# Hybrid mLSTM/HGRN2 block on 8 cores: stacked gate weights, sums on the vector engine, rows spread by DMA, a reordered step list and a shared last scaling

## The chip, the cores and the metric

The kernel runs on the 8 cores of one Trainium2 chip, one program for all of them. A core's TensorE is called PE here, its weight loads PEld, VectorE DVE, ScalarE ACT, GpSimd POOL, and SP is the engine that issues most of the DMA. The metric is the device time in microseconds of the slowest core. There is no exchange between cores: each core owns 128 of the 1024 tokens and recomputes what it needs of the others.

## The reference

One encoder layer on x (1, 1024, 1024) with a memory of 256 tokens. Cut to what is computed:

```python
z = rmsnorm(x, norm_mix_g);  proj = z @ w_in           # 4 kinds of mLSTM columns, 5 of HGRN2, 2 merge gates
qk = silu(dwconv(ml_qk));  gates = ml_g + ml_gate_b    # 16 gate columns: 2 directions x (input, forget) x 4 heads
h = mlstm_scan(q, k, v, i, log_sigmoid(f)) + flip(mlstm_scan(flip(...)))
#   hc = num / max(|den|, exp(-m_t)),  den = sum(sc) + w_inter * (q . n_state)
y_m = head_rmsnorm(h, ml_norm_g) * sigmoid(ml_o)
y_h = head_rmsnorm(hgrn2_scan(...) + flip(...), hg_norm_g) * silu(hg_g)
x = x + (sigmoid(gate_m) * (y_m @ w_branch_m) + sigmoid(gate_h) * (y_h @ w_branch_h)) @ w_out
x = x + cross_attention(rmsnorm(x, norm_x_g), rmsnorm(mem, norm_mem_g))      # 4 heads, 256 memory tokens
u = rmsnorm(x, norm_ffn_g);  up = u @ w_up
x = x + (gelu(dwconv(up[:, :2816])) * up[:, 2816:]) @ w_down
return rmsnorm(x, norm_final_g)
```

## The kernel before, in words

All of it is one list of steps, `STEPS`, and each engine walks through this list in the same order. A step is a tuple such as `("KX", 2, 0)`; PE does its matmuls into one of four PSUM pairs of banks (`PAIR`, the step's number modulo 4, before the FFN), and DVE and ACT drain it and release the pair. `AT[step]` is the step's number, `pe_done` counts finished steps. Engines that are late in their own list make PE wait, either for data or for a free pair.

Projections over all 1024 tokens use a split precision: an operand is divided into a high part (`zhi`, `whi`) by ACT and a low part (`zlo`, `wlo`) by DVE, and the product is three fp32r matmuls, hi*hi, hi*lo and lo*hi. Matmuls on the core's own window of 130 tokens (`WIN`) are plain fp32. In the trace one plain fp32 matmul shows as two PE records, one fp32r matmul as one.

- **Start.** `WARM` = 14 matmuls of `ones` on `ones`. Then the step `gate`: 16 gate columns, padded to 128, over 1024 tokens, for each of 8 slabs k of x as 2 x 3 matmuls of 512 columns; behind each k from 1 to 6 comes one twelve-matmul part of the first value projection `("Vn", 0, 0)` (`value_parts`). x arrives in 8 DMAs; ACT makes `zhi` and the square `sq`, DVE makes `zlo` (`low(k)`) and adds the squares (`add_squares`). `ssq` first does four parts of `("Vn", 0, 1)` and then sums the squares over partitions with two 512-column fp32 matmuls; `norms` turns them into 1/rms (`rs`). `rcol` does half of the K projection and then turns `rs` into columns with 8 one-column matmuls.
- **Gate rows.** ACT copies the gate rows from PSUM to `grow`, DVE scales them, ACT takes the logarithm of the sigmoid in step `("Vn", 0, 1)`, and DVE makes decays, running sums and weights from them (`gate_decays`, `gate_sums`, `gate_weights`), ahead of the first K convolution.
- **Stage 1.** For each of 4 pairs of heads: V, K, the two forget projections, I, transposes, and the states `Kst` and `HGst`. Before `Kst` DVE clears one PSUM bank (`clear`).
- **Window.** The HGRN2 levels `hL` 0 to 6, with Q, O, HG and the steps `mb` as fillers between them. The six `mb` steps spread rows of `rowr` (one row for each direction and head) over 128 partitions: a matmul with the selector `sel`, 24 in all. `mSA` and `mN` are the mLSTM window: `mN` makes, for each head and direction, two numerator blocks and one denominator block, each from three matmuls (`E` with the values or with `ones`, and two with the state `Cst` and `qw`). DVE then does the division. `ho` is the HGRN2 output, `msq` and `hsq` are head norms (column sums by a matmul with `ones`).
- **Merge and attention.** `MG` (8 gate panels), `BM`, `BH`, `OUT`, the mem norm `ssm` (a sum over 8 tiles by 8 matmuls with `ones`), `KX`, `VX`, the x norms `n2` and `n3` (8 matmuls with `ones` each), `QX`, scores `xsA/xsB`, `xtA/xtB`, `xa`, `OX`.
- **FFN.** 11 rounds of `UA`, `UG` and `DN`; `DN` accumulates x's new value in one PSUM pair. `DN 10`, the last, first adds the residual x2 by 8 matmuls with `ident` (its name in the trace is cut to `x`). Its weights are split into `whx`/`wlx`, which hold two halves, and so the splits of `DN 10` wait for the matmuls of `DN 9`. Then ACT squares both halves of the row with a sum, ACT makes the root, DVE the reciprocal and `y = psum * 1/rms * gain` in two halves, and ACT issues both output DMAs.

The weights come in 1 MB panels through a ring of three, later four, slots in the order of the steps; SP issues each when the slot's last reader is done. `FREED_BY` says behind which step a half is split.

The lines that the prediction touches, as they are before:

```python
STEPS += [("KX", 0, 0), ("n2",)] + [("KX", j, c) for j in range(4) for c in range(2) if j + c] + [("VX", 0), ("VX", 1)]
...
                        if k == 2:
                            pe.wait_ge(hi_done, 1)
                        pe.wait_ge(z_hi, k + 1)
                        for b in range(2):
                            mm(o[b], hi[:, k], zhi[:, k, t[b]], k == 0, False)
                        pe.wait_ge(z_lo, k + 1)
                        for b in range(2):
                            mm(o[b], hi[:, k], zlo[:, k, t[b]], False, False)
                        pe.wait_ge(*((gate_lo, 1) if k < 2 else (lo_done, 1)))
                        for b in range(2):
                            ins = mm(o[b], lo[:, k], zhi[:, k, t[b]], False, k == KT - 1)
```

## Time and profile before

| | us |
|---|---|
| median of 3 timed runs (lowest, highest) | 865.79 (865.47, 866.51) |
| the profiled execution, device time | 864.07 |
| its span, slowest core (all cores 860.1 to 862.3) | 862.3 |
| PE busy in that span | 843.4 (98%) |
| DVE, ACT, POOL busy | 411.2, 288.7, 16.4 |
| mean DMA rate | 138 GB/s |

The times of the rows are those of the slowest core, in us from its first instruction. A time is read as start, then length; "x28" is the number of records that were merged. A row of PE overlaps its successor by its drain, so what a matmul costs is the distance from one start to the next.

### The profile page before, as it was taken

The page shows a single profiled execution, that of the slowest core. Times are in us where ns is not written, and L with a number is a line of the kernel's source. Part 1 is how long each engine was busy: PE and PEld are TensorE (multiplying, and loading weights), DVE is VectorE, ACT ScalarE, POOL GpSimd, SP SyncE. Part 2 cuts the span into 40 slices and gives each one's busy share as a digit, 9 for nine tenths or more (in the row PEclk, how much of TensorE's full clock was granted, in tenths as well). Part 3 has the DMA queues.
Part 4 walks back from the last instruction along what each step waited for, and adds up shares of the span by engine and source line. Part 5 has one row for each costly group of instructions (what it writes and reads, how often), then busy time and mean ns, then how long its engine had stood idle before and what let it go on. Part 6 is the DMA issues. An engine that isn't in the chain of part 4 may idle for free.

```text
span 862.3 us, 15086 instructions; the slowest of 8 cores (860.1 to 862.3 us)
## 1 busy us (share of the span) xinstructions
PE 843.4 (98%) x6348; PEld 801.8 (93%) x6348; DVE 411.2 (48%) x710; ACT 288.7 (33%) x475; POOL 16.4 (2%) x37
## 2 busy tenths in 40 slices
PE   5999999999999999999999999999999999999996
PEld 5888999989999899998999999999999998999995
DVE  4779751174411744117431777562525322465664
ACT  5672442235322153221522341051304333322333
POOL 0000000000000000000003000000000000000000
PEclk9999999999999999999999999899999999999998
DMA  8600321002210022100215865129897582999980
GB/s 249 191 35 0 107 90 50 1 2 93 104 50 1 1 99 98 50 1 1 106 42 166 271 216 190 50 81 288 252 291 245 188 245 58 311 341 340 336 276 25
DMA packets 19904, 119.38 MB, mean 138 GB/s; under 512 B 3674, under 2 KB 4314, under 8 KB 6398
## 3 DMA queue, kind: packets, MB, share of 16 engines
q1 hardware_dynamic: 18456, 115.76, 40.9%
q0 software_dynamic: 944, 2.13, 0.8%
q8 instruction: 51, 0.84, 0.4%
q10 hardware_dynamic: 438, 0.53, 0.2%
q14 instruction: 15, 0.12, 0.1%
HBM read 117.87 MB, written 0.52 MB: 137 GB/s over the span
## 4 chain that ended last, share of the span: by engine, by line
PE 90%; DVE 5%; ACT 2%; issue 2%; DMA 0%; DVEq 0%; ACTq 0%; POOL 0%
PE ps L498 84%; PE ps L591 4%; PE ps L596 2%; DVE wlo L1371 0%; ACT whi L922 0%; DMA hT<-in_key_mask 0%; DVE wlx L1371 0%; DVE kcv L1562 0%; DVE kcv L1564 0%; DVE grow L1497 0%; ACT grow L999 0%; ACT whx L922 0%; DVE kwn L1671 0%; DVE kpre L1544 0%; DVE gtmp L1397 0%
## 5 line engine op out<-in xcount | busy, mean ns | idle before, releaser
L498 PE MATMUL ps<-whi,zhi 128*128 128x256 f32 (+1 forms) x608 | 174.0, 286 | 0.0
L498 PE MATMUL ps<-wlo,zhi 128*128 128x256 f32 (+1 forms) x608 | 172.0, 283 | 0.0
L498 PE MATMUL ps<-whi,zlo 128*128 128x256 f32 (+1 forms) x608 | 172.0, 283 | 0.0
L498 PEld LDWEIGHTS ps<-wlo,zhi 128*128 128x128 f32 x608 | 116.6, 192 | 0.6 <-issue 0.2
L498 PEld LDWEIGHTS ps<-whi,zhi 128*128 128x128 f32 x608 | 116.6, 192 | 0.7 <-issue 0.2
L498 PEld LDWEIGHTS ps<-whi,zlo 128*128 128x128 f32 x608 | 116.6, 192 | 0.0
L1371 DVE TENSOR_TENSOR wlo<-raw,whi 128x1024 fp32r<-128x1024 f32 x40 | 48.6, 1224 | 137.0 <-ACT whi L922 136.8
L498 PE MATMUL ps<-zw,raw 128*128 128x130 f32 (+1 forms) x864 | 100.1, 275 | 0.0
L498 PEld LDWEIGHTS ps<-zw,raw 128*128 128x128 f32 x864 | 98.5, 191 | 0.3
L498 PE MATMUL ps<-zhi,whi 128*128 128x512 f32 x208 | 80.3, 392 | 0.0
L498 PE MATMUL ps<-zhi,wlo 128*128 128x512 f32 x208 | 79.7, 390 | 0.0
L498 PE MATMUL ps<-zlo,whi 128*128 128x512 f32 x208 | 79.7, 389 | 0.0
L498 PE MATMUL ps<-u,raw 128*128 128x128 f32 (+1 forms) x608 | 69.9, 274 | 0.0
L498 PEld LDWEIGHTS ps<-u,raw 128*128 128x128 f32 x608 | 69.2, 191 | 0.3
L922 ACT ACTIVATE whi<-raw 128x1024 fp32r<-128x1024 f32 x40 | 42.0, 1058 | 66.8 <-PE ps L498 63.7
L965 ACT ACTIVATE nat<-ps,rcol 128x256 f32<-128x256 f32 x56 | 22.2, 476 | 75.1 <-PE ps L498 74.7
L498 PEld LDWEIGHTS ps<-zhi,wlo 128*128 128x128 f32 x208 | 39.0, 188 | 8.3
L498 PEld LDWEIGHTS ps<-zlo,whi 128*128 128x128 f32 x208 | 39.1, 188 | 7.9
L498 PEld LDWEIGHTS ps<-zhi,whi 128*128 128x128 f32 x208 | 38.6, 188 | 7.3
L591 PE MATMUL ps<-nat,kwn 128*128 128x257 f32 (+1 forms) x224 | 38.4, 328 | 0.6 <-DVE ps L1642 0.6
L591 PEld LDWEIGHTS ps<-nat,kwn 128*128 128x128 f32 x224 | 33.7, 191 | 4.0 <-issue 1.1
L1371 DVE TENSOR_TENSOR wlx<-rawd,whx 128x1024 fp32r<-128x1024 f32 x22 | 26.8, 1225 | 7.7 <-ACT whx L922 7.7
(373 smaller groups left out, 1290.3 us busy)
## 6 DMA issues: line engine op xcount, KB each, us to landing
raw<-in_w_UG SPq DMA_DIRECT2D x11, 1024.0 KB, 10.4
rawd<-in_w_DN SPq DMA_DIRECT2D x11, 1024.0 KB, 9.0
raw<-in_w_MG SPq DMA_DIRECT2D x6, 1024.0 KB, 5.9
raw_late<-in_w_UA SPq DMA_DIRECT2D x6, 1024.0 KB, 10.5
raw<-in_w_UA SPq DMA_DIRECT2D x5, 1024.0 KB, 10.5
xall<-in_x_all SPq DMA_DIRECT2D x8, 512.5 KB, 12.4
raw<-in_w_K SPq DMA_DIRECT2D x4, 1024.0 KB, 4.7
raw<-in_w_B SPq DMA_DIRECT2D x4, 1024.0 KB, 7.6
```

The source lines that it names most:

```text
L498: return pe.matmul(o, l, r, start=start, stop=stop)
L591: ins = pe.matmul(o, key(i), value(i), start=i == 0, stop=i == CHUNKS - 1, skip_group_check=True)
L596: return pe.transpose(o, i, ident[0:k, 0:k])
L922: A_(half_part(whi, w, j, h), half_raw(w, j, h), ACT.Copy).then_inc(hi_done, 1)
L965: line.free(A_(nat[:, c, 0:HD] if c < CHUNKS else (vA, iA)[v][:, heads], src, ACT.Copy, scale=rcol[:, c:c + 1]))
L1371: TT(half_part(wlo, w, j, h), half_raw(w, j, h), half_part(whi, w, j, h), ALU.subtract).then_inc(lo_done, 1)
```

## The change

- **Gate weights stacked.** The low part of the gate weights no longer has a tile of its own: its 4 columns per group stand beside the 4 high ones in the same 128-column tile, 4 columns further. Two matmuls of 512 columns per slab half then give hi*z and lo*z in different rows. ACT copies 40 rows instead of 36, POOL moves the low rows to the high ones' partitions by 2 DMAs and adds them (36 x 2048).
- **Start.** `WARM` is 4. At k = 1 the first parts of both value steps are done together, first all that need only the high weights (`first_value_parts`). The step `ssq` keeps one part of `("Vn", 0, 1)`; two move behind it. DVE adds squares in between the low parts. `rcol` transposes one row of `rs`, and the half K projection goes back behind it. The logarithm of the gates moves on ACT behind `("Vn", 0, 0)`'s eviction, which no longer waits for `zw`.
- **Rows by DMA.** `mb` leaves the list of steps. POOL writes the rows of `rowr` to DRAM (6 DMAs) during stage 1 and reads them back spread over 128 partitions into `E`, `qw` and `em` (3 DMAs, about 520 KB each, in pieces of 520 or 524 bytes). Their DVE and ACT work hangs on other steps (`ROW_WORK`).
- **Sums on DVE.** The state part of the denominator (`denominator_terms`, 16 three-operand instructions of 130 columns), the pair sums ahead of `msq`, the mem squares ahead of `ssm` (8 tiles to 1) and the x squares ahead of `n2` and `n3` (8 tiles to 2). The mem square moves on ACT from `ssm` to `MG 4`.
- **Fillers.** `HG 2` stands ahead of `hT`, `HG 3` ahead of `mN 3`, `MG 0` ahead of `msq`, `n2` behind both `KX 0`, `VX 1` behind `QX`. `u` for the attention is made at `KX 2` and `KX 3`, four tiles each, where it was eight at `KX 0`. DVE clears the first `Kst` bank before it weights the second keys.
- **The end.** The residual goes into PSUM at `n3`. `whd`/`wld` hold the weights of odd `DN`, and the splits of `DN 10` move to `DN 8`. y is multiplied by the gain first, then by 1/rms, one half on ACT and one on DVE; SP issues one of the two output DMAs.

```diff
-WARM = 14
+WARM = 4
...
-          ("mc",), ("O", 1), ("mb", 0, 0), ("hL", 3), ("O", 2), ("mb", 0, 1), ("hL", 4), ("O", 3), ("mb", 2, 0), ("mb", 2, 1), ("hL", 5),
...
+          ("mc",), ("O", 1), ("hL", 3), ("O", 2), ("hL", 4), ("O", 3), ("hL", 5), ("HG", 0), ("hL", 6), ("mSA",), ("HG", 1), ("hXA",), ("hXB",), ("HG", 2), ("hT",), ("hx",), ("mN", 0), ("mN", 1),
+          ("mN", 2), ("HG", 3), ("mN", 3), ("ho", 0), ("ho", 1), ("MG", 0), ("msq",), ("hsq", 0), ("hsq", 1)]
...
+ROW_WORK = {("O", 1): [(0, 0)], ("O", 2): [(0, 1)], ("hL", 6): [(1, 0)], ("mSA",): [(1, 1)]}
...
+            def first_value_parts():
+
+                pe.wait_ge(hi_done, HALF_NO[("V", 0, 0)] + 1)
+                hi, lo = [half_part(t, "V", 0, 0)[:, 0] for t in (whi, wlo)]
+                outs = [(pair_of(AT[("Vn", 0, i)])[:, c * BC:(c + 1) * BC], slice((4 * i + c) * P, (4 * i + c + 1) * P), c) for i in range(2) for c in range(4)]
+                for o, t, c in outs:
+                    mm(o, zhi[:, 0, t], hi, c % 2 == 0, False)
+                    mm(o, zlo[:, 0, t], hi, False, False)
+                pe.wait_ge(lo_done, HALF_NO[("V", 0, 0)] + 1)
+                for o, t, c in outs:
+                    mm(o, zhi[:, 0, t], lo, False, False)
...
+                        pe.wait_ge(*((gate_lo, k + 1) if k < 2 else (lo_done, 1)))
                         pe.wait_ge(z_hi, k + 1)
                         for b in range(2):
-                            mm(o[b], hi[:, k], zhi[:, k, t[b]], k == 0, False)
+                            mm(o[b], both[:, k], zhi[:, k, t[b]], k == 0, False)
                         pe.wait_ge(z_lo, k + 1)
                         for b in range(2):
-                            mm(o[b], hi[:, k], zlo[:, k, t[b]], False, False)
-                        pe.wait_ge(*((gate_lo, 1) if k < 2 else (lo_done, 1)))
-                        for b in range(2):
-                            ins = mm(o[b], lo[:, k], zhi[:, k, t[b]], False, k == KT - 1)
-                        if 0 < k < KT - 1:
+                            ins = mm(o[b], both[:, k], zlo[:, k, t[b]], False, k == KT - 1)
+                        if k == 1:
+                            first_value_parts()
...
+                    pe.wait_ge(den_in, 2 * (j + 1))
+                    for d in range(2):
+                        ins = mm(two(n, 3 * WIN)[:, d, 2 * WIN:3 * WIN], ones[:], den_terms[:, d, j], True, True)
...
-                    pe.wait_ge(mem_sq, 1)
-                    for k in range(KT):
-                        ins = mm(pair_of(n)[:, 0:M], ones[:], Kx[:, k], k == 0, k == KT - 1)
-                    return ins
+                    pe.wait_ge(mem_sums, 1)
+                    return mm(pair_of(n)[:, 0:M], ones[:], Kx[:, 0], True, True)
...
+            for r in (0, BWD):
+                pool.dma_start(grow_low[r:r + ML_HEADS], grow_both[r + ML_HEADS:r + 2 * ML_HEADS, :, 0:SEQ]).then_inc(g_low, 16)
+            pool.wait_ge(g_low, 32)
+            pool.tensor_tensor(grow[:, :, 0:SEQ], grow[:, :, 0:SEQ], grow_low, ALU.add).then_inc(g_sum, 1)
...
+            pool.wait_ge(pe_done, AT[("Q", 1)] + 1)
+            pool.dma_start(E[:].rearrange("p d h t -> p (d h) t"), spread(0, WIN)).then_inc(e_in, 16)
...
+            def denominator_terms(h):
+
+                for d in range(2):
+                    line.free(STT(den_terms[:, d, h], qw[:, d, 2 * h], Cst[:, h, d, 0, HD:HD + 1], E[:, d, h], ALU.mult, ALU.add))
+                dve.wait_ge(dve_line, line.n)
+                for d in range(2):
+                    STT(den_terms[:, d, h], qw[:, d, 2 * h + 1], Cst[:, h, d, 1, HD:HD + 1], den_terms[:, d, h], ALU.mult, ALU.add).then_inc(den_in, 1)
...
+                elif (kind, *a) == ("MG", 0):
+                    dve.wait_ge(m_sq, 1)
+                    pairs = ym[:].rearrange("p (h i) t -> p i h t", i=2)
+                    TT(pairs[:, 0], pairs[:, 0], pairs[:, 1], ALU.add).then_inc(m_sums, 1)
```

Three places in the order of instructions. First DVE at the start, where the slabs' low parts (`zlo`), the split of the first value weights (`wlo<-raw,whi`) and the sums of squares (`rs`) follow one another. Before:

```order
L1459 SCALAR_TENSOR_TENSOR zlo<-xall,col,zhi 128x1024
L1452 ISA [waits z_hi,x_ld3]
L1459 SCALAR_TENSOR_TENSOR zlo<-xall,col,zhi 128x1024
L1371 TENSOR_TENSOR wlo<-raw,whi 128x1024 [waits hi_done]
L1452 ISA [waits z_hi,x_ld4]
L1459 SCALAR_TENSOR_TENSOR zlo<-xall,col,zhi 128x1024
L1464 TENSOR_TENSOR rs<-sq 128x1024 [waits sq_done]
```

The same place now:

```order
L1503 ISA [waits z_hi,x_ld3]
L1510 SCALAR_TENSOR_TENSOR zlo<-xall,col,zhi 128x1024
L1515 TENSOR_TENSOR rs<-sq 128x1024 [waits sq_done]
L1422 TENSOR_TENSOR wlo<-raw,whi 128x1024 [waits hi_done,sq_used]
L1515 TENSOR_TENSOR rs<-rs,sq 128x1024 [waits sq_done]
L1503 ISA [waits z_hi,x_ld4,sq_used]
L1510 SCALAR_TENSOR_TENSOR zlo<-xall,col,zhi 128x1024
L1515 TENSOR_TENSOR rs<-rs,sq 128x1024 [waits sq_done]
```

Sums of squares now stand between the low parts; the last three of seven stay behind the last low part, where there were six. Second, PE at the first mLSTM head of the window (`mN 0`), with `hx` ahead of it. Before:

```order
L498 MATMUL ps<-hgx,ones 128x16
L498 MATMUL ps<-qkx,ones 128x8 x2
L498 MATMUL ps<-E,vA 128x130
L498 MATMUL ps<-qw,Cst 128x130 x2
L498 MATMUL ps<-E,vA 128x130
L498 MATMUL ps<-qw,Cst 128x130 x2
L498 MATMUL ps<-E,ones 128x130
L498 MATMUL ps<-qw,Cst 128x130 x2
```

The whole of it now, where `X` is the tile that holds DVE's denominator terms:

```order
L515 MATMUL ps<-hgx,ones 128x16
L515 MATMUL ps<-qkx,ones 128x8 x2
L515 MATMUL ps<-E,vA 128x130
L515 MATMUL ps<-qw,Cst 128x130 x2
L515 MATMUL ps<-E,vA 128x130
L515 MATMUL ps<-qw,Cst 128x130 x2
L515 MATMUL ps<-E,vA 128x130
L515 MATMUL ps<-qw,Cst 128x130 x2
L515 MATMUL ps<-E,vA 128x130
L515 MATMUL ps<-qw,Cst 128x130 x2
L515 MATMUL ps<-X,ones 128x130 x2
```

A head's 18 matmuls are 14, and its last two wait for DVE. Third, DVE between `hx` and the second head. Before, and then now:

```order
L1739 TENSOR_TENSOR mht<-eh,ps 128x4 x2
L1744 TENSOR_TENSOR mht<-hT,mht 128x4x2 x2
L1827 TENSOR_TENSOR ps<-ps,mht 128x2x3
L1828 TENSOR_TENSOR dm<-ps,em 128x260
L1829 SCALAR_TENSOR_TENSOR dm<-ps,dm 128x260
L1830 RECIPROCAL rec<-dm 128x260
```

```order
L1819 TENSOR_TENSOR mht<-hT,mht 128x4x2 x2
L1706 SCALAR_TENSOR_TENSOR X<-qw,Cst,E 128x130 x2
L1709 SCALAR_TENSOR_TENSOR X<-qw,Cst,X 128x130 x2
L1706 SCALAR_TENSOR_TENSOR X<-qw,Cst,E 128x130 x2
L1709 SCALAR_TENSOR_TENSOR X<-qw,Cst,X 128x130 x2
L1894 TENSOR_TENSOR ps<-ps,mht 128x2x3
L1895 TENSOR_TENSOR dm<-ps,em 128x260
L1896 SCALAR_TENSOR_TENSOR dm<-ps,dm 128x260
L1897 RECIPROCAL rec<-dm 128x260
```

Eight of the sixteen new DVE instructions stand between `hx` and the first head's division, and eight more between the first and the second head's.

## Rows read from the trace of the kernel before

**Rows 1.** The page: PE's busy time and the DMA share in 40 slices.

```profile
PE 843.4 (98%) x6348; PEld 801.8 (93%) x6348; DVE 411.2 (48%) x710; ACT 288.7 (33%) x475; POOL 16.4 (2%) x37
...
DMA  8600321002210022100215865129897582999980
```

**Rows 2.** What PE waited for: us in all, times, longest us.

```profile
PE ps L498 <- issue: 10.3, 4, 8.8
```

**Rows 3.** Timeline, 8.8 to 42 us: start us, us, engine, line, what.

```profile
8.82 6.13 PE L498 MATMUL ps<-ones 128*128 128x128 f32 x28 [8.82 <-issue]
...
10.41 1.28 DVE L1459 SCALAR_TENSOR_TENSOR zlo<-xall,col,zhi 128x1024 fp32r<-128x1024 f32 x1 [4.97 <-ACT zhi L1035]
...
30.60 7.51 DVE L1464 TENSOR_TENSOR rs<-rs,sq 128x1024 f32<-128x1024 f32 x6
...
40.20 1.88 PE L498 MATMUL ps<-rs,ones 128*128 128x512 f32 x4
```

**Rows 4.** Timeline, 22 to 23.3 us, PE: a gate pair and what follows.

```profile
22.71 0.62 PE L498 MATMUL ps<-zhi,wlo 128*128 128x512 f32 x2
23.16 0.28 PE L498 MATMUL ps<-whi,zhi 128*128 128x256 f32 x1
```

**Rows 5.** Timeline, 52 to 59 us: the gates' logarithm on ACT, the norm columns on PE.

```profile
52.19 1.16 ACT L996 ACTIVATE gtmp<-grow,gbias 36x1025 f32<-36x1025 f32 x1 [5.55 <-DVE grow L1498]
...
56.01 1.84 PE L498 MATMUL ps<-ident,rs 128*128 128x1 f32 x16
...
57.84 1.06 ACT L1003 ACTIVATE gtmp<-gtmp 36x1025 f32<-36x1025 f32 x1
```

**Rows 6.** Timeline: three starts on PE that came late.

```profile
104.53 0.89 PE L591 MATMUL ps<-nat,kwn 128*128 128x257 f32 x3 [0.65 <-DVE ps L1642]
...
660.65 0.36 PE L498 MATMUL ps<-mhi,whx 128*128 128x256 f32 x1 [0.50 <-issue]
...
702.20 3.69 PE L498 MATMUL ps<-Kx,qx 128*128 128x256 f32 x16 [0.52 <-issue]
```

**Rows 7.** Groups by shape, PE: the row-spreading matmuls (busy us, mean ns).

```profile
L498 PE MATMUL ps<-rows,Xf 36*128 36x130 f32 x32 | 4.4, 282 | 0.0
...
L498 PE MATMUL ps<-rows,Xf 36*128 36x131 f32 x16 | 2.1, 277 | 0.0
```

**Rows 8.** Timeline, 543.6 to 544.4 us, PE: one denominator's three matmuls.

```profile
543.66 0.40 PE L498 MATMUL ps<-E,ones 128*128 128x130 f32 x2
543.90 0.61 PE L498 MATMUL ps<-qw,Cst 128*128 128x130 f32 x4
544.35 0.39 PE L498 MATMUL ps<-E,vA 128*128 128x130 f32 x2
```

**Rows 9.** Timeline, 610 to 614 us, PE: the column sums over mem's 8 tiles.

```profile
610.27 3.62 PE L498 MATMUL ps<-Kx,ones 128*128 128x256 f32 x16
```

**Rows 10.** DVE: a 130-column three-operand group; first and last row of one head.

```profile
L1580 DVE SCALAR_TENSOR_TENSOR qT<-qk_in,col,qT 128x130 f32<-128x130 f32 x6 | 2.1, 355 | 0.2
...
546.62 0.17 DVE L1827 TENSOR_TENSOR ps<-ps,mht 128x6 f32<-128x6 f32 x1 [4.81 <-issue]
...
550.48 0.43 DVE L1835 TENSOR_TENSOR tot<-hpart 128x260 f32<-128x260 f32 x1
```

**Rows 11.** Timeline, 849 to 862 us: the end, all engines.

```profile
849.77 1.95 PE L498 MATMUL ps<-ident,x 128*128 128x128 f32 x16
...
852.50 0.47 PE L498 MATMUL ps<-whx,hhi 128*128 128x512 f32 x1 [0.78 <-DVE wlx L1371]
...
855.55 0.60 ACT L1263 ACTIVATE y<-ps 128x512 f32<-128x512 f32 x1 [0.70 <-PE ps L498]
...
857.77 1.41 DVE L1937 SCALAR_TENSOR_TENSOR y<-ps,fin,gfin 128x512 f32<-128x512 f32 x2
...
858.55 1.00 ACTq L1269 DMA_DIRECT2D out_rows<-y  x2
```

**Rows 12.** DMA issues: KB each, us from issue to landing.

```profile
xw<-in_x_win POOLq DMA_DIRECT2D x1, 528.0 KB, 5.3
```

More of the change, by code:

```diff
@@ L145, in half_before @@
 def half_before(w, j, h):
+    if w == "DN" and j:
+        return ("DN", j - 2, h) if j > 1 else None
     i = HALF_NO[(w, j, h)]
@@ L602, in step @@
                 if kind == "gate":
-                    pe.wait_ge(gate_hi, 1)
-                    hi, lo = half_part(whi, "gate", 0, 0), half_part(wlo, "gate", 0, 0)
+                    both = half_part(whi, "gate", 0, 0)
                     o = [two(n, HALF)[:, b] for b in range(2)]
@@ L1158, in step @@
                     release(n, o_gate if kind == "O" else m_gate, j + 1)
+                    if (kind, j) == ("MG", 4):
+                        act.wait_ge(xm_ld, 16)
+                        act.wait_ge(y_m, 1)
+                        act.wait_ge(y_h, 1)
+                        A_(Kx[:], xm[:], ACT.Square).then_inc(mem_sq, 1)
                 elif kind == "mc":
@@ L1479, in _ @@
             low(3)
+            add_squares(1)
             split("V", 0, 1)
+            add_squares(2)
             low(4)
-            add_squares(1)
+            add_squares(3)
+            low(5)
+            low(6)
+            add_squares(4)
+            low(7)
             for k in range(5, KT):
-                low(k)
-            for k in range(2, KT):
                 add_squares(k)
@@ L1669, in step @@
                         dve.wait_ge(pe_done, AT[("HGst", j - 1, a[1])] + 1)
+                    elif a[1]:
+                        clear(AT[("Kst", 0, 0)], HD + 1)
                     src = pair_of(n)[:, 0:CHUNKS * P].rearrange("p (c n) -> p c n", n=P)
@@ L1678, in step @@
                     else:
-                        clear(AT[("Kst", j, 0)], HD + 1)
+                        clear(AT[("Kst", j, 0 if j else 1)], HD + 1)
                         window_conv(j)
@@ L1688, in step @@
                 elif kind == "Str":
-                    clear(AT[("Kst", j, 1)], HD + 1)
+                    if j:
+                        clear(AT[("Kst", j, 1)], HD + 1)
                     for h in range(2):
@@ new lines, in step @@
+                    if j == 0:
+                        dve.wait_ge(c_col, 1)
+                        dve.wait_ge(e_in, 16)
+                        line(TT(E[:, d], E[:, d], bc(ccol[:, BWD * d:BWD * d + ML_HEADS].rearrange("p (h o) -> p h o", o=1), [P, ML_HEADS, WIN]), ALU.add))
+                        dve.wait_ge(late_ld, 32)
+                        line(TT(E[:, d], E[:, d], view(cmask, d * WIN, [0, ML_HEADS], [1, WIN]), ALU.min))
+                        dve.sem_inc(e_arg, 1)
+                        return
```

278 lines of the change are left out of this document (158 added, 120 removed), and 2 rows, old and new, of the table STAGE1.

## The prediction

> **What bounds the kernel now.** I read the page first. PE is busy for 843.4 of 862.3 us, and the other engines for less than half of it [rows 1]. Then who PE waited for: the view names four stretches of 10.3 us together, of which 8.8 us is the time before the first matmul [rows 2]. So the time is a sum of matmuls with a head and a tail, and a part of the change is worth what it takes off PE's list, less what it makes PE wait. I therefore priced each edit on PE by the distance from one start to the next, and then asked of every new wait whether DVE or a DMA is there in time. The sum is made against the profiled execution (864.07 us with a span of 862.3). The median of the timed runs, 865.79 us, stands 1.7 us above it, and the forecast is given on the median.
>
> **Start (term A).** Two 512-column fp32r matmuls take 0.45 us (22.71 to 23.16), so one takes 0.23 us and a 256-column one half of that, 0.12; a value part of twelve is 1.44 us [rows 4]. The gate step loses 16 of its 48 matmuls, which is 3.7 us. That is not what the start gains, because PE is then fed by DVE. In the trace the squares were all summed at 30.60 + 7.51 = 38.1 us, and PE came to the column sums only at 40.20 [rows 3]; PE was the late one. In the changed order PE has 32 gate matmuls (7.4 us) and eight value parts (11.5 us) ahead of the sums, 18.9 us after the first low part at 10.41 + 1.28 = 11.7 us [rows 3], if nothing starves it. DVE has the same work as before, in another order: three sums of 1.25 us (7.51 over 6) move ahead of the last low part, which pushes that part by some 0.6 us to 31.2, and three stay behind it. The squares are summed at about 31.2 + 3.8 = 35.0, and PE, which needs the last low part at 31.2, two gate pairs' worth of work (0.9) and one value part (1.4) after it, is there at 34.1. So the sums start at 35.0 in place of 40.2: 5.2 us earlier. Two value parts, 2.9 us, have moved behind them, which leaves 2.3. The eight norm columns took 1.84 us as pairs of fp32 records [rows 5]; as transposes, which show as one record each, I take half, a gain of 0.85 (bounds 0 and 1.8). **A = 3.1 us.**
>
> The warm-up speaks against this. The 28 records of `ones` take 6.13 us for 14 matmuls of 128 columns, 0.43 us each, where 130 columns take 0.23 later [rows 3, 8]: a pace of the lower level, 1.2 GHz. With 4 in place of 14 this stretch is 1.7 us long, PE then waits for slabs, and the first gate matmuls may run at half pace. It costs little while PE waits anyway: gate work of slabs 0 and 1 and the first value parts are 1.9 + 2.9 us, at half pace 9.6 us from 11.7 on with the waits between, so PE is behind by 2 us at slab 2 and has caught up at slab 4. The price if the slow pace lasts through slab 3 is another 3 us, and A is then near zero. The Trainium skill, "TensorE: Matmul & The Clock Gate", in its part on the clock gate, says that the array runs at half rate until it has been kept busy and that idling throttles it again. By that rule A would be smaller than 3.1, by what of slabs 2 and 3 runs slowly.
>
> The gate logarithm is one chain on ACT from 52.19 to 58.9, 6.7 us [rows 5]. It now starts behind `rcol` and an eviction. `rcol` ends at 35.0 + 1.8 + 2.9 + 2.9 + 5.8 + 0.9 = 49.3 us; with about 1.8 us of eviction the logarithm ends at 57.8, 1.1 us earlier, and the two splits that stood behind it now stand ahead of it, so that DVE starts its gate chain some 3 us earlier. POOL's two copies and its add have from about 37 us until DVE needs them near 46; nothing in the trace is like that add, and if it were 5 us late it would still be ahead of ACT's turn at 51. That bounds it to nothing.
>
> **First state (B).** `Kst` at 104.53 waited 0.65 us for DVE's clear [rows 6]. That clear now stands ahead of the weighting of the keys. **B = 0.65** (bounds 0 and 0.65).
>
> **Rows by DMA (C).** The 24 selector matmuls show 4.4 + 2.1 = 6.5 us [rows 7], less some 0.1 us of overlap behind each of four groups: **C = 6.1.** What replaces them must be in time. The nearest DMA is POOL's `xw`, 528 KB in 5.3 us [rows 12]. The first copy is issued behind `Q 1` and needed behind `O 1`, some 16 us later by the places of these steps; the second and third have more. On DVE the PSUM reads become SBUF reads of the same width. So no cost; the bound from above is in the rivals.
>
> **Denominators (D).** Three matmuls of 130 columns take 0.69 us (543.66 to 544.35), 0.22 to 0.23 each [rows 8]. Two directions, four heads: 24 of them become 8. **D = 3.6.**
>
> **Column sums (E).** `ssm`: eight 256-column matmuls take 3.62 us [rows 9], seven go: 3.0. `n2`: six fp32 matmuls at 0.22 go: 1.3. `msq`: four go: 0.9. **E = 5.2.** `n2` stands behind both `KX 0` halves, and DVE's three sums fit under the second. The mem sums are made under `MG 4` to `MG 7`, with more than 10 us to spare.
>
> **Small waits (F).** The starts at 660.65 and 702.20 came 0.5 us late each [rows 6]. The first is `KX`, held while DVE made eight tiles of `u`; the second is the scores right behind `QX 3`. Four tiles at a time and `VX 1` between them cover both, and one more such wait at `VX 1` goes: **F = 1.4** (bounds 0 and 1.6).
>
> **`n3` (G).** It loses six matmuls (1.3) but gets the eight residual ones, 1.8 us, and then waits for the last of DVE's sums: the x2 add, ACT's square, two sums of some 0.45 us, about 2.4 us behind `OX 3`, against 1.8 of matmuls. **G = -1.05.**
>
> **The end (H, I).** The residual starts at 849.77 and the last `DN` at 852.50, held by the split of its weights [rows 11]. Both go: **H = 2.7.** Behind the last matmul at about 855.5 the trace has the square, the root and the small DVE chain, then two DVE halves of 0.7 us one after the other from 857.77 [rows 11], and two DMA issues on one queue. Now the gain is multiplied during the root, both scalings run side by side, and each has its own queue: the second half is ready some 0.8 us earlier. **I = 0.8** (bounds 0.3 and 1.2).
>
> **New waits (J).** One head's division takes DVE 4.3 us (546.62 to 550.9); one term costs about 0.3 us by the 355 ns of the group with the same form [rows 10], so four for a head are 1.25 with their wait. Counted from the start of `mN 0`: DVE has the terms of heads 0 and 1 at 2.2 and 3.4 us, PE needs them at 2.7 and 5.8. DVE then does head 0 until 7.7 and the terms of heads 2 and 3 until 10.2; PE needs the third at 8.9, where DVE has it at 9.0. DVE ends the fourth head at 24.2 (with 1.0 for `HG 3`), ACT squares 1.1 us, DVE adds pairs 0.7: `msq` can start at 26.1. PE has 14 x 0.22 for each of four heads, `HG 3`, 24 matmuls of `ho` and `MG 0`: 25.0. **J = -1.35** (bounds 0 and -4). Queued behind this wait are `hsq` and the rest of `MG`; `y_m` and `y_h` are needed seven panels (25 us) later.
>
> The sum is 3.1 + 0.65 + 6.1 + 3.6 + 5.2 + 1.4 - 1.05 + 2.7 + 0.8 - 1.35 = 21.1 us. 864.07 - 21.1 = 843.0 for the profiled execution, and 865.79 - 21.1 = **844.7 us** on the median. With every bound at its good end (A 4, J 0, G -0.5, I 1.2) it is 841.5. With A at 0.5, J at -4, B, F at 0 it is 852, and not all of these come together.
>
> **Rivals.**
> 1. *The start gives nothing*: half pace through slab 3, or POOL's add late. For it speaks the warm-up's own pace [rows 3], against it that DVE's last low part, not PE, sets 31.2. Price 3.1: 847.8 us.
> 2. *DVE becomes the bound in the window.* If a term costs its full 0.36 us with a wait each, and the weighting of `qw` runs late, DVE is 2 us further behind at the fourth head, and `ho` waits too: J = -4, 847.4 us. For it speaks that DVE has 17.3 us of divisions on 25.0 us of PE; against, that the other DVE work there is under 2 us.
> 3. *Weight DMA takes back what the window gives.* DMA is at eight and nine tenths from `MG` on [rows 1], and the panels are asked for sooner. Against it: in the trace PE never waited for a panel, and the four-slot ring runs ahead. If `ssm`, `n2` and `KX` gains go back, 5.3 us: 850.0.
> 4. *Slower than before*: the row copies. They read DRAM in pieces of 520 bytes, 1024 for each copy, where `xw` has one run per partition; DVE waits for `e_in` in `O 1`, with the HGRN2 levels queued behind it, on which PE's `hL` waits. They decide once the first lands 16 + 21 = 37 us behind its issue, seven times `xw`'s 5.3 [rows 12]; from there the kernel is slower, at twelve times by 26 us (892). The Trainium skill, "DMA: Bandwidth & Descriptors", section "SWDGE vs HWDGE vs iDMA", adds that POOL writes such descriptors to SBUF and that DVE locks it out in its two-port mode. No row here shows a copy delayed so.
>
> **How the numbers follow.** The forecast has 0.62, rival 1 0.13, rival 2 0.10, rival 3 0.11, rival 4 0.04 with half of it beyond the point. Two in ten lie outside 841 to 851 at the most. A difference of 0.2% (1.7 us) is about what can be told from none. Faster 0.97, same 0.01, slower 0.02.
>
> **What would show it.** Right: the column sums on PE start at 35, the K halves at about 49, `Kst` 0 near 100.7; no selector matmul; `mN` heads of 14; PE waits of about 1 us at `msq` and half a microsecond at `n3`, none ahead of the last `DN`; PE busy near 823. Wrong: DVE waiting for the DMA of `E`, PE for `raw` in `MG` to `KX`, or matmuls at half pace beyond 20 us.

## The result, and the profile after

The changed kernel took 852.53 us in its profiled execution, against 864.07 before. The ratio to the kernel before is 0.985, 95% interval 0.983 to 0.988: some 12.7 us faster, where 21.1 were forecast. Its four timed runs were 852.5, 853.3, 871.3 and 869.3 us (median 861.3, before 865.6); in the last two, two and four of the cores ran at a mean granted clock of 0.96, which no core did in the two others, and the ratio leaves them out. The direction was right, the size was not, and the time lies outside the forecast range of 841 to 851 us.

The page of the slowest core, core 6 (span 850.6 us; the engines' busy time, and the DMA share in 40 slices, as in [rows 1]):

```profile
PE 824.6 (97%) x6178; PEld 782.4 (92%) x6178; DVE 424.1 (50%) x738; ACT 285.9 (34%) x473; POOL 28.9 (3%) x50
...
DMA  8700231001310014100122989238886551999990
```

PE's busy time fell by 18.8 us, near the forecast 823, while the span fell by 11.7. So PE waits more than before. The list of its waits on that core (us in all, times, longest us), against the single row of [rows 2]:

```profile
PE ps L515 <- issue: 9.5, 2, 9.0
PE ps L515 <- ACTq L1320: 3.7, 1, 3.7
PE ps L515 <- DVE zlo L1510: 2.7, 3, 1.7
PE ps L629 <- issue: 1.8, 1, 1.8
PE ps L515 <- DVE ym L1915: 0.8, 1, 0.8
PE ps L515 <- DVE nrm L1960: 0.3, 1, 0.3
PE ps L515 <- DVE X L1709: 0.2, 1, 0.2
```

The last three are the forecast waits (`msq`, `n3`, the denominators) at about their forecast size. The third, for DVE's low parts at the start, is what the forecast had set aside with "if nothing starves it". The second and the fourth were not forecast. The second stands inside `QX`; the chain of waits there, 640 to 700 us (start us, us, what):

```profile
640.00 29.59 PE ps L515 x249
669.59 0.02 issue
669.60 5.83 DMA raw<-in_w_VX
675.43 0.02 issue
675.46 1.06 ACT whx L947
676.51 0.28 ACT Kx L1221
676.79 0.02 issue
676.81 0.03 ACTq L1320
676.84 0.04 issue
676.88 23.18 PE ps L515 x160
```

PE does not wait for these weights. It waits for a PSUM pair that ACT has not emptied (that of `KX` 3,1, which `QX` 2 takes next), and ACT waits for the weights. ACT's own rows show why (timeline, start us, us):

```profile
660.33 1.07 ACT L947 ACTIVATE whx<-raw_late 128x1024 fp32r<-128x1024 f32 x1 [1.55 <-PE ps L515]
675.46 1.06 ACT L947 ACTIVATE whx<-raw 128x1024 fp32r<-128x1024 f32 x1 [14.06 <-DMA raw<-in_w_VX]
676.42 0.37 ACT L1221 ACTIVATE Kx<-ps 128x256 f32<-128x256 f32 x1
676.90 0.60 ACT L1225 ACTIVATE Vx<-ps 128x512 f32<-128x512 f32 x1
```

The split of `VX` 1's first half idles ACT for 14.06 us, and the evictions of the last `Kx`, of `Vx` and of `QX` 0 stand behind it. The change moved `VX` 1 behind `QX` 3 in the list of steps. Its panel moved with it, since panels are loaded in the order of the steps. Its split did not: `FREED_BY` hangs it where the half slot comes free, at `KX` 3,1 and `VX` 0. Three orders hold one operation, and only two of them moved.

What followed the wait is seen in the granted clock. One stretch, 672 to 684 us, on the core that ended first and the one that ended last (us, PE busy, PEclk, DMA share, GB/s):

```profile
core 1: us, PE busy (x), PEclk, DMA share, GB/s
...
672.00:684.00 12.00, 11.13 (x97) 1.00 0.59 211
...
core 6: us, PE busy (x), PEclk, DMA share, GB/s
...
672.00:684.00 12.00, 8.27 (x50) 0.72 0.45 170
```

Core 6 ran 6.8 us of this at 0.5, 1.2 GHz in place of 2.4; cores 0, 2, 4 and 7 ran 3.4 us at it; cores 1, 3 and 5 none. The kernel before never left full clock between 546 and 857 us on any core.

The third part of the shortfall lies in the gate rows. First DVE, then POOL on core 6 (timelines, 42 to 56 us), then the same two rows of DVE on core 4:

```profile
45.74 5.66 DVE L1483 SCALAR_TENSOR_TENSOR rs<-sq 128x1024 f32<-128x1024 f32 x1
51.56 2.29 DVE L1561 TENSOR_TENSOR grow<-grow,rs 36x2048 f32<-36x2048 f32 x1 [0.15 <-DVE rs L1483]
```

```profile
45.71 4.62 POOL L1360 TENSOR_TENSOR grow<-grow,Sst 36x2048 f32<-36x2048 f32 x1 [5.26 <-DMA Sst<-grow]
```

```profile
47.11 1.23 DVE L1483 SCALAR_TENSOR_TENSOR rs<-sq 128x1024 f32<-128x1024 f32 x1
52.85 2.29 DVE L1561 TENSOR_TENSOR grow<-grow,rs 36x2048 f32<-36x2048 f32 x1 [4.52 <-POOL grow L1360]
```

The root's last step takes DVE 1.23 us on core 4 and 5.66 us on core 6, where POOL's add had begun 0.03 us before it. Over the eight cores: on cores 2, 5 and 6 the add started first, this row takes 5.52 to 5.66 us, and PE waits 1.7 to 1.9 us at the norm columns (the fourth row of the list of waits). On the other five the row started first or had ended, it takes 1.23 us, and PE does not wait there; those five wait at 88 to 91 us instead, 1.6 to 2.0 us, for the end of DVE's chain of gate rows. Core 4, waits of PE from 80 to 100 us:

```profile
PE ps L515 <- DVEq L1760: 1.7, 1, 1.7
```

So each core pays once, at one place or the other. In either case the multiply of the gate rows starts only when the add, or the row that it held up, is over: at 51.56 and 52.85 us, where the kernel before (core 4) had it at:

```profile
49.61 2.29 DVE L1497 TENSOR_TENSOR grow<-grow,rs 36x2048 f32<-36x2048 f32 x1
```

### The profile page after: what moved, and what is told of

The parts are those of the page before. It is cut to its first block, busy times and chain, and to the rows that moved or that the text cites. A ratio compares the mean times of both kernels' runs of the same rounds, so it can differ in the third digit from the quotient of the medians.

```text
span 850.6 us, 14782 instructions; the slowest of 8 cores (843.8 to 850.6 us)
## 1 busy us (share of the span) xinstructions
PE 824.6 (97%) x6178; PEld 782.4 (92%) x6178; DVE 424.1 (50%) x738; ACT 285.9 (34%) x473; POOL 28.9 (3%) x50
## 4 chain that ended last, share of the span: by engine, by line
PE 91%; DVE 4%; DMA 2%; issue 1%; ACT 1%; SPq 0%; DVEq 0%; ACTq 0%
PE ps L515 85%; PE ps L624 4%; PE ps L629 2%; DMA xall<-in_x_all 1%; DVE rec L1897 1%; DMA raw<-in_w_VX 1%; DVE hpart L1899 0%; DVE rs L1515 0%; DVE X L1706 0%; DVE X L1709 0%; DVE tot L1902 0%; DVE dm L1895 0%; DVE dm L1896 0%; DVE zlo L1510 0%; ACT zhi L1061 0%
## 5 line engine op out<-in xcount | busy, mean ns | idle before, releaser
L515 PE MATMUL ps<-zw,raw 128*128 128x130 f32 (+1 forms) x864 | 102.3, 279 | 0.0
L515 PEld LDWEIGHTS ps<-zw,raw 128*128 128x128 f32 x864 | 100.7, 194 | 0.3
L515 PE MATMUL ps<-u,raw 128*128 128x128 f32 (+1 forms) x608 | 72.7, 281 | 3.7 <-ACTq L1320 3.7
L515 PEld LDWEIGHTS ps<-u,raw 128*128 128x128 f32 x608 | 71.9, 197 | 4.3 <-ACTq L1320 3.9
L515 PE MATMUL ps<-zhi,wlo 128*128 128x512 f32 x192 | 74.8, 389 | 0.0
L515 PEld LDWEIGHTS ps<-zhi,wlo 128*128 128x128 f32 x192 | 36.0, 188 | 7.6
L1422 DVE TENSOR_TENSOR wlx<-raw,whx 128x1024 fp32r<-128x1024 f32 x12 | 14.7, 1225 | 37.3 <-ACT whx L947 37.2
```

Source lines behind the costliest of these rows:

```text
L515: return pe.matmul(o, l, r, start=start, stop=stop)
L1422: TT(half_part(wlo, w, j, h), half_raw(w, j, h), half_part(whi, w, j, h), ALU.subtract).then_inc(lo_done, 1)
```

## By stretches

From the profiled executions, PE's start of a step to its start of a later one, median of eight cores:

| stretch | before | after | gained | forecast |
|---|---|---|---|---|
| start to `Kst` 0 | 104.7 | 104.0 | 0.7 | 3.75 (A, B) |
| `Kst` 0 to `mSA` | 425.0 | 417.6 | 7.4 | 6.1 (C) |
| `mSA` to `BM` 0 | 72.7 | 69.8 | 2.9 | 3.15 (D, part of E, J) |
| `BM` 0 to `KX` 0 | 46.4 | 43.8 | 2.6 | 3.0 (E, `ssm`) |
| `KX` 0 to `xsA` | 52.7 | 53.7 | -1.0 | 2.7 (E, `n2`; F) |
| `xsA` to `DN` 0 | 55.2 | 56.1 | -0.9 | -1.05 (G) |
| `DN` 0 to the last matmul | 97.75 | 94.95 | 2.8 | 2.7 (H) |
| last matmul to the end | 6.8 | 6.8 | 0.0 | 0.8 (I) |

Two rows miss by 3 us and more, the first and the fifth. The kernel's time is that of its slowest core, and there the fifth is worse: 56.1 us on core 6, 3.4 us more than before.

## The experiments

On the chips of the experiments a granted clock of 0.81 set in, in most profiles from 715 to 745 us on, on some cores earlier (from 468 us), on one chip in many short stretches. One such stretch adds 16 to 19 us to a core. So medians are compared between kernels that shared a chip, starts in a trace where its cores are at full clock, and the spans of single cores where their mean granted clock is alike.

**Late split.** One line is changed:

```
-_LATER = {("KX", 0): ("OUT", 2), **{("DN", i): ...
+_LATER = {("KX", 0): ("OUT", 2), ("VX", 1): ("QX", 2), **{("DN", i): ...
```

> The changed kernel, with one thing moved: ScalarE and VectorE split the two halves of VX 1 behind step QX 2, no longer behind KX 3,1 and VX 0. Main theory: in the changed kernel the split of VX 1 stands in ScalarE's order ahead of the copies out of Kx, Vx and QX 0, but its weights are only asked for at 669.60 us and land at 675.43, so PE waits 3.8 to 4.0 us inside QX (672.88 to 676.88 on core 6) on every core, and the granted clock falls to 0.5 behind that wait on five of eight cores (3.4 or 6.8 us, worth another 1.7 to 3.4 us there). With the split moved both should go: xsA starts 3.8 to 4.0 us earlier after QX 0 (22.5 to 23 us behind it on core 6, against 26.8), no clock of 0.5 between 670 and 690 us, and the time falls by 4 to 7 us, to 846 to 849 us. Rival A: the wait only moves, to the split of VX 1 before its own matmuls or to a weight panel of QX; then less than 1.5 us is gained. Rival B: the fall of the clock has nothing to do with the wait; then the cores with it keep it, and the slowest core gains 4 us at most.

**VX 1 ahead of QX.** The step goes back to its old place, and the exception of `VX` 2 too:

```
-... + [("VX", 0)]
-STEPS += [("QX", j) for j in range(4)] + [("VX", 1), ("xsA",), ...
+... + [("VX", 0), ("VX", 1)]
+STEPS += [("QX", j) for j in range(4)] + [("xsA",), ...
-_LATER = {("KX", 0): ("OUT", 2), **{...
+_LATER = {("KX", 0): ("OUT", 2), ("VX", 2): ("QX", 2), **{...
```

> The changed kernel with VX 1 put back ahead of QX 0, and the split of VX 2 behind QX 2, as in the kernel before; all else as changed. Main theory: the 3.9 us wait inside QX goes as it does with the later split, and what comes back is at most the short wait at xsA that the kernel before had there (0.5 us or so): 846.5 to 850 us, within 1 us of the other cure. Rival: the weights of QX, whose panels then load behind VX 1's, are late instead and the time stays within 1 us of the changed kernel's.

**Warm-up of 14.** `WARM = 4` becomes `WARM = 14`.

> The changed kernel with 14 warm-up matmuls as before, in place of 4; nothing else changed. The forecast's term A counted on the first gate matmul starting 4.2 us earlier with the 4. Theory one (data bound start): on core 6 the first slabs are then waited for between 24 and 26 us, and the clock falls to 0.5 there, so starting 3.7 us earlier gave the slowest core nearly nothing; with 14 the sums of squares start at 35.5 to 36.5 us on every core as with 4 on core 6, no core shows 0.5 before 60 us, and the time of the slowest core stays within 1 us of the changed kernel's (851.5 to 853.5). Theory two (issue bound start, as forecast): all of it comes 2 to 3 us later and the time rises to 854.5 to 856.

**The kernel before, with VX 1 moved and nothing else** (the edit of the second run, backwards).

> The kernel before with one part of the change alone: VX 1 behind QX 3, its splits where the rule then puts them (behind KX 3,1 and VX 0), and no exception for VX 2. Main theory: this part alone makes the wait inside QX of 3.8 to 4 us, and a clock of 0.5 behind it on some cores, so the time rises by 3 to 7 us over the kernel before, to 868.5 to 872.5 us. Rival: the wait needs the other parts (in the kernel before the weights have had more time to land, since PE is slower up to there), and the time stays within 1 us of the kernel before.

The four shared a chip. Their medians, 886.3, 886.4, 887.6 and 899.9 us beside 884.2 for the kernel before, are covered by the clock of 0.81, and no time follows from the medians of the first three. The stretch from `KX` 0 to `xsA` tells them apart on the cores at full clock there: 49.4 us with the late split, 50.6 with `VX` 1 ahead, 53.6 to 56.1 in the changed kernel with 14 warm-up matmuls, and 55.9 to 58.0 for the kernel before with the one step moved, against 52.7 without. So `VX` 1 behind `QX`, with its split moved too, is 1.2 us quicker than ahead of it: what the forecast saw in the move was there. In the kernel before, the step alone costs 3.2 to 5.3 us, and its trace (core 3) shows the same mechanism in a kernel that has no other part of the change; ACT's timeline:

```profile
690.20 1.06 ACT L922 ACTIVATE whx<-raw 128x1024 fp32r<-128x1024 f32 x1 [13.26 <-DMA raw<-in_w_VX]
```

Its ratio to the kernel before is 1.0045, interval 1.001 to 1.008, or 3.9 us slower. Cores of the same kind agree: at a mean granted clock of 0.98 and over their median span is 865.2 us against 861.2, at 0.955 to 0.98 it is 882.0 against 879.0. In that second kind the late split has 859.5 us, `VX` 1 ahead 860.7 and the 14 warm-up matmuls 864.8, where the changed kernel had 864.5 on the same chip later.

Of the expectations on the warm-up, theory one holds in what it says of the time, and fails in two of its signs. With 14 the sums of squares start at 34.5 to 37.9 us (expected 35.5 to 36.5), and three of eight cores show 0.5 before 60 us, where none was expected. Against theory two, the sums of squares start at 35.9 us and `Kst` 0 at 103.5 (medians of eight) with 14, and at 35.9 and 103.3 with the four of the late split, though the first gate matmul starts 3.6 us later.

With the late split the six cores that show 49.4 have no clock of 0.5 in 670 to 690 us, which speaks against rival B. The changed kernel and the late split were run side by side:

> The changed kernel itself, once more, beside the next one on the same chip. Expected: the same 3.0 to 4.0 us wait of PE inside QX in the trace, and a time about 1.5% under the kernel before on the same chip.

> The changed kernel with the split of VX 1 behind QX 2, beside the changed kernel on the same chip. Main theory: 4 to 7 us less than the changed kernel beside it (0.5 to 0.8%), so about 2.1% under the kernel before. Rival: the wait comes back elsewhere behind QX and the two are within 1.5 us.

Medians 869.72 and 863.46 us: 6.3 us less, inside the 4 to 7 expected. The changed kernel shows 0.5 behind the wait on six of eight cores, the late split on none, so both rivals are down, and its `KX` 0 to `xsA` is 49.4 us on all eight (changed: 53.0 to 56.4). The stretch of 672 to 684 us there, core 0 of the late split:

```profile
672.00:684.00 12.00, 12.00 (x103) 1.00 0.83 279
```

and ACT's timeline, with the split now behind the eviction of `QX` 2 and no idle time for weights:

```profile
674.15 0.39 ACT L1240 ACTIVATE qx<-ps 128x260 f32<-128x260 f32 x1 [3.19 <-PE ps L515]
674.72 2.01 ACT L947 ACTIVATE whx<-raw 128x1024 fp32r<-128x1024 f32 x2 [0.19 <-ACT qx L1240]
```

Its parts: on the three cores of the first profile that kept their clock the stretch took 52.3 to 53.2 us, 2.9 to 3.8 more than 49.4, which is the wait. With 3.4 us at 0.5 it took 53.7 to 54.3, with 6.8 us 56.1, so the slow clock adds some 1 and 3 us.

The second expectation failed in one point: against the kernel before, the ratios were 1.0065 (1.0044 to 1.0086) and 0.998 (0.997 to 0.999), not 0.985 and 0.979, though by the medians of all runs (879.72 us before) both are faster. The clock of 0.81 explains it, as far as the records go. Of the 136 core records of before under 900 us only 22 have such a stretch, of the changed kernel's 64 there are 54. Cores of the same kind compare as on the first chip (mean granted clock, median span, count):

| | 0.98 and over | 0.955 to 0.98 |
|---|---|---|
| before | 861.2 (114) | 878.0 (22) |
| changed | 847.7 (10) | 864.2 (54) |
| late split | 840.6 (4) | 859.2 (92) |

The changed kernel is 13.5 and 13.8 us ahead in either column, and the late split 5.0 to 7.1 more. But it falls into the second column more often, and on that chip this ate the whole gain of the changed kernel in the ratio. Why it does is not settled: the work is denser, but no run varied the density alone.

**On a third chip**, four kernels with the late split: as it is; with `WARM = 14`; with half of `K` 0's product put back ahead of the norm columns; and with `HG` 2 moved between `hXA` and `hXB`. The third edit:

```
 if kind == "rcol":
+    m = AT[("Kp", 0, 0)]
+    pe.wait_ge(free[PAIR[m]], TURN[m])
+    transposed(m, "K", 0, 0, (0,))
     pe.wait_ge(rs_done, 1)
...
-    return transposed(n, "K", j, a[1])
+    return transposed(n, "K", j, a[1], (0, 1) if j or a[1] else (1,))
```

> The same kernel as in the first run (changed, with the split of VX 1 behind QX 2), on another chip, since all kernels of that first chip ran their last 100 to 300 us at a granted clock of 0.81, which covers a difference of this size; the trace of that run already had no wait in QX. Main theory: 846 to 849 us, 4 to 7 us under the changed kernel, the slowest core's xsA at most 20.5 us behind its QX 0, and no clock of 0.5 between 670 and 690 us. Rival: the 4 us come back as another wait behind xsA, and the time stays above 850.5 us.

> The split of VX 1 behind QX 2, and 14 warm-up matmuls in place of 4. Theory one (the start waits for data): within 1 us of the kernel with 4, since the first slabs are waited for in the one and not in the other; the sums of squares start between 35 and 37 us in both on the slowest core. Theory two (as forecast in term A): the whole kernel is 2 to 3 us later with 14, 848 to 851 us.

> The split of VX 1 behind QX 2, and half of K 0's product back ahead of the norm columns, as in the kernel before. In the changed kernel PE waits 2.1 us ahead of the norm columns for the root of the sums of squares on most cores (48.7 to 50.7 us), for the transposes have nothing in front of them. Theory one: K's product covers that wait and nothing behind waits longer in return (the gate rows that come out of the columns are needed only at the decays, 33 us later), so 2 us less, 844 to 847 us. Theory two: the columns end 6.5 us later, the chain of the gate rows on ScalarE and VectorE is later by as much, and PE waits for it ahead of Kst 0 or at the decays: no gain, or up to 4 us slower.

> The split of VX 1 behind QX 2, and HG 2 between hXA and hXB in place of behind both, so that the 32 matmuls of one column each (4.8 us together) no longer stand in one piece. Both kernels so far show a granted clock of 0.5 for 3.4 or 6.8 us just behind that piece on nearly every core (528 to 538 us). Theory one: the low rate of work in the piece is what the clock answers to, the fall goes on most cores, and the time falls by 1.5 to 3 us to 844 to 847 us. Theory two: two pieces of 2.4 us bring it as well, or hT is then late, and the time stays within 0.5 us of the kernel without this edit.

Medians 916.34, 916.98, 919.01 and 915.31 us, and 935.1 for the kernel before; all ran with stretches of 0.81, so the absolute forecasts can't be judged, and only differences are read. PE does not wait in `QX` on any of the eight cores of the first. Fourteen warm-up matmuls cost 0.6 us: the start waits for data, theory one. On core 3 the four-matmul kernel waits 1.5 us for low parts up to 60 us and the other 0.4, and their `Kst` 0 start at 102.0 and 102.3 us, although the first gate matmul of the one starts 3.6 us earlier and the other ran at 0.81 from 24 to 39 us. (On cores 0 and 2 the kernel with 14 is 4 us later; there the clock fell to 0.5 at the start too.) `K` ahead of the norm columns costs 2.7 us, theory two: `Kst` 0 of cores 0 to 3 starts at 106.5 to 108.1 us in place of 101.3 to 102.6. The expectation was wrong in its premise: PE waits at the columns only where POOL's add starts first, on one to four of eight cores in the profiles of the first two chips, and not on cores 0 to 3 of this one. With the edit it waits behind them, for ACT's and DVE's work on the keys (core 3, 45 to 110 us):

```profile
PE ps L629 <- DVE kcv L1635: 1.4, 1, 1.4
PE ps L515 <- DVEq L1613: 1.3, 1, 1.3
PE ps L515 <- DVEq L1763: 1.0, 1, 1.0
```

These are 3.7 us, where the kernel as it is has one wait of 1.7 us there. The rest of that core's 4.5 us is 0.7 us at the sums of squares and a clock of 0.5 from 86.0 to 89.4 us.

`HG` 2 between the two pieces is 1.0 us quicker by the medians, but all of cores 0 to 3 still fall to 0.5 at 535 to 544 us. That does not support theory one; whether 1.0 us is more than the scatter (912.2 to 922.9 us) is open.

**Gate rows and msq.** Open was where the rest of term A went. The control is the late split; then DVE adds the low gate rows:

```
-            pool.wait_ge(g_low, 32)
-            pool.tensor_tensor(grow[:, :, 0:SEQ], grow[:, :, 0:SEQ], grow_low, ALU.add).then_inc(g_sum, 1)
...
-                dve.wait_ge(g_sum, 1)
+                dve.wait_ge(g_low, 32)
+                line(TT(grow[:, :, 0:SEQ], grow[:, :, 0:SEQ], grow_low, ALU.add))
```

and in the third also `("MG", 0), ("MG", 1), ("msq",)` for `("MG", 0), ("msq",)`.

> The changed kernel with the split of VX 1 behind QX 2, as the measure for the next two on the same chip. Expected: PE waits 2.0 us for VectorE at 88 to 90 us, with VectorE idle for 4.8 us up to 51.4 behind GpSimd's add of the low gate rows (4.60 us).

> As the control, but the low gate rows are added by VectorE right behind the root, in place of GpSimd. Main theory: term A of the forecast is held by the chain copy of the gate sums, DMA of the low rows (7.3 us), GpSimd's add (4.6 us), multiply, decays; PE waits for its end at 88 to 90 us. VectorE needs 2.3 us for the same add by its own multiply of the same shape, so the multiply starts 2.0 to 2.4 us earlier (49.0 in place of 51.4), the wait at 88 to 90 us goes and Kst 0 starts 1.5 to 2.2 us earlier; the time falls by 1.5 to 2.2 us against the control. Rival: the splits and sums that VectorE has behind it set that place in any case, or PE gets there earlier only to wait at Kst 0; then less than 0.7 us.

> As the one before, and msq behind MG 1 in place of behind MG 0. Main theory: PE's wait of 1.1 us (term J of the forecast) is covered by the 6 us of MG 1, so 0.9 to 1.1 us less than the one before. Rival: the wait moves to hsq or to BM 0, and the two agree within 0.4 us.

Medians 885.64, 883.40 and 883.39 us. The add on DVE gains 2.2 us by them, as expected, and 1.9 us by cores of the same kind (857.0 against 858.9 us, 0.955 to 0.98). Its rows (core 6, timeline):

```profile
45.87 2.29 DVE L1559 TENSOR_TENSOR grow<-grow,Sst 36x2048 f32<-36x2048 f32 x1 [0.15 <-DVE rs L1481]
48.19 2.29 DVE L1560 TENSOR_TENSOR grow<-grow,rs 36x2048 f32<-36x2048 f32 x1
```

The multiply starts at 48.19 us against 49.96 in the control, whose DVE idles 4.5 us up to there behind POOL's add (4.8 expected). The control's PE waits 1.4 to 1.7 us at 88 to 91 us on six cores (2.0 expected), with the edit 0.4. On every core the norm columns start 13.3 to 13.4 us behind the sums of squares, where the control has up to 15.4, and `Kst` 0 starts at 101.2 us (median of eight) against 103.2. With `msq` later its wait of 0.8 us is gone from the list, and `mSA` to `BM` 0 falls by 1.1 us for the same clock (67.0, 68.7 and 70.3 us with none, 3.4 and 6.8 us at 0.5, against 68.1, 69.8 and 71.4). The medians of the runs do not show these 1.1 us, and cores of the same kind show 0.4 (856.6 against 857.0), so their worth in the whole is open.

**All three together**, beside the changed kernel:

> The changed kernel, as the measure for the next one on the same chip: some 1.3 to 1.5% under the kernel before.

> The changed kernel with all three edits: split of VX 1 behind QX 2, add of the low gate rows on VectorE, msq behind MG 1. Main theory: the gains found one by one add up, 6.3 + 1.5 to 2.2 + 1.1 = 8.9 to 9.6 us less than the changed kernel beside it. Rival: the slowest core is set by falls of the clock at the start, which the edits don't touch, and the gain is 6 to 7 us.

Medians 886.71 and 861.26 us. Their distance is no measure of the edits, since in five of the six runs of the changed kernel two or more cores had more of the clock of 0.81; for the same reason its own expectation, 1.3 to 1.5% under the kernel before (881.99), is not met. Profiled the two took 871.28 and 860.91 us, 10.4 us less. The median of cores with one stretch of 0.81 is 864.5 for the changed kernel and 856.0 with the three edits, 8.5 us less, against 8.9 to 9.6 expected for the time and 6 to 7 by the rival. Against the kernel before on that chip the ratio is 0.976, interval 0.974 to 0.978. It is the fastest version of the study beside the kernel before on one chip, about 21 us under it. PE's list of waits on its slowest core:

```profile
PE ps L515 <- issue: 9.4, 2, 8.9
PE ps L515 <- DVE zlo L1508: 3.2, 4, 2.0
PE ps L515 <- DVEq L1759: 0.4, 1, 0.4
PE ps L515 <- DVE nrm L1959: 0.3, 1, 0.3
PE ps L515 <- DVE X L1708: 0.2, 1, 0.2
```

## Why the prediction was wrong, step by step

- **A, start, 3.1: failed.** The sums of squares started at 36.4 us (median) for the forecast 35.0, and the norm columns at 50.1 for 48.4. DVE's last low part ended at 32.0 us on core 6, for the forecast 31.2; 0.7 us of that was there before the first moved sum (fourth low part at 19.42 us, 18.71 before). A slip in the sum is without effect: 31.2 + 0.9 + 1.4 is 33.5, not 34.1, and 35.0 bound in either case. The step that failed is the sentence on POOL's add, "That bounds it to nothing". It counted the add as ready near 46 us. It begins there, since the DMA of the low rows lands at 43 to 47.5 us, and it takes 4.6 us where the same shape takes DVE 2.29. Then DVE's multiply, ACT's logarithm and DVE's decays follow in one chain, which reaches PE at 88 to 91 us. Rival 1 had named "POOL's add late"; it held 2 us of the start, as the run with the add on DVE shows. With that edit `Kst` 0 came 3.6 us earlier than in the kernel before, close to the 3.75 of A and B; 1.3 us of it is that its sums of squares started at 35.1 us and not at 36.4, as they do in other profiles of the changed kernel's start too (34.7 to 36.4). So the remaining 1 us is of the size by which profiles differ.
- The warm-up was weighed against the wrong bound. Four or fourteen differ by 0.6 us by the medians and 0.3 by cores of the same kind, since DVE's low parts set the pace. PE waited 1.7 us for one of them on core 6, and the clock fell to 0.5 at 27.2 us there, the forecast's own sign of being wrong. The rule of the Trainium skill that the prediction cites is borne out by that trace: idling was followed by half rate. With 14 matmuls the same wait was there (1.4 to 2.0 us on six of eight cores), and the clock fell behind it on two of them.
- The Trainium skill has both prices of that add. "GPSIMD Engine Reference", section "3.1 Elementwise — side-by-side cycle accounting", states 4497 ns for an fp32 add of 2048 columns and 2293 ns on DVE; the trace has 4.62 and 2.29 us and agrees. The Trainium skill, "SBUF — State Buffer", section "Who interferes with whom", states that a DVE instruction with two SBUF inputs and a GpSimd instruction that reads SBUF block each other, the one that starts first going on; the 5.66 us beside 1.23 agree.
- **B:** right with A, as far as the two can be told apart.
- **C, rows by DMA, 6.1:** right. From one start to the next the 24 selector matmuls had taken 6.1 us; the stretch gained 7.4, and the other 1.3 us lie between matmuls that did not change, without a cause shown. The first copy landed 12.9 to 14.3 us behind its issue, 2.4 to 2.7 times `xw`'s 5.3, and DVE needed it 7.0 to 8.3 us later, so it did not wait, and rival 4 fell.
- **D, E, J, the window:** right. 2.9 for 3.15, and `msq` waited 0.8 us (1.1 in all) for the forecast 1.1.
- **E, `ssm`:** right. The step takes 0.43 us from its first start to the next step's, where it took 3.45. The stretch gained 2.6; 0.35 us went in the `OUT` matmuls, and why is open.
- **F, small waits, 1.4: failed, the largest miss.** The step said that `VX` 1 between `QX` 3 and the scores covers a wait, and looked only at what PE would have to do. It did not ask where `VX` 1's split hangs, nor when its weights are asked for (669.60 us) against the place of the split in ACT's order (660 us). `KX` to `xsA` lost 1.0 us at the median and 3.4 on the slowest core; with the split moved it gains 3.3, more than the 2.7 forecast, so the waits that F named were there, and only the split was left out of the sum.
- **G, `n3`:** right, -0.9 for -1.05. **H:** right, 2.8 for 2.7.
- **I, the end, 0.8: failed.** The gain's second half is multiplied on DVE ahead of the small chain, not beside it. After (core 6, timeline):

```profile
844.09 0.60 ACT L1285 ACTIVATE y<-ps 128x512 f32<-128x512 f32 x1 [0.71 <-PE ps L515]
...
844.86 0.69 DVE L2020 TENSOR_TENSOR y<-ps,gfin 128x512 f32<-128x512 f32 x1 [0.33 <-ACTq L1286]
844.90 0.29 ACT L1288 ACTIVATE fin<-fin 128x1 f32<-128x1 f32 x1
...
846.47 0.49 DVE L2029 TENSOR_SCALAR y<-y,fin 128x512 f32<-128x512 f32 x1
```

  ACT has the root at 845.2, but DVE comes to its chain at 845.46, and scaling starts 2.38 us behind the square where it was 2.22 [rows 11]. Side by side the two halves take 0.73 us in place of 1.41, so y is ready 0.5 us earlier behind the square, for the 0.8 forecast. Nothing of it is left at the end of the span, which runs on for 0.79 us behind the landing of the last output DMA, where it was 0.43 before. With the add on DVE it is 0.43 again; why is open.
- Rivals 2 and 3 did not come: neither the window nor a panel made PE wait, except through the split. The forecast looked for PE waiting "for `raw` in `MG` to `KX`"; the load was late one stage further on and held PE through ACT.

In sum on the slowest core: about 6 us for `VX` 1 and its clock, 3 for the start, 2 of which are the gate rows', 0.8 for the end and 0.4 in `OUT`, less the 1 that the stretch of C gave more.

## What to carry to other kernels

A step that is moved has a place in several orders: PE's list, the order of the loads, and the place on each other engine where its operands are prepared. Ask of each whether it moves too, and compare the time at which the data land with the turn of the engine that reads them, for an engine that works in order holds back everything behind. An auxiliary operation on an idle engine is free only if it ends before its reader's turn: price it there, with the transfer ahead of it.

## What the runs showed of the hardware

- A wait of 2.6 to 3.8 us on PE in the middle of dense work brought a granted clock of 0.5 for 3.4 or 6.8 us on five of eight cores in one profile and six in another, on none when the wait was gone. The clock fell between 1.2 us ahead of the wait's end and 0.7 us behind it. The length of the wait did not decide it: in the first profile cores 1 and 3 waited 3.6 and 3.3 us and kept their clock, core 2 waited 2.6 us and did not. The slow clock cost some 1 and 3 us beside the wait itself.
- Another fall begins within 2.2 us of the end of `hXA` and `hXB`: 16 fp32 matmuls of one column, 32 records, 3.4 to 3.6 us at full clock, during which PE counts as busy. Six of eight cores of the changed kernel have it (from 527.8 to 531.0 us on), all eight of the kernel before, three, four and seven in three profiles with the late split. At 0.5 for 3.4 us it costs 1.7 us in the stretch `mSA` to `BM` 0, for 6.8 us 3.3. That these matmuls cause it is not shown; parting them did not end it.
- A DVE row of 1.23 us took 5.5 to 5.7 us when a POOL add over 36 partitions was under way; when DVE started first, POOL's add took up to 5.6 us in place of 4.6.
- The clock of 0.81 set in on pairs of cores at one moment, not on all four of a die. In the changed kernel on the second chip cores 6 and 7 have it and 4 and 5 don't, 745 to 840 us:

```profile
core 4: us, PE busy (x), PEclk, DMA share, GB/s
...
745.00:840.00 95.00, 95.00 (x710) 1.00 0.79 276
...
core 6: us, PE busy (x), PEclk, DMA share, GB/s
...
745.00:840.00 95.00, 95.00 (x618) 0.81 0.81 278
```
